# Turning the operands of two index query projections: weights stationary, all 288 tokens moving

## What was changed

For items 1 and 2 the weights are stationary (128 columns at a time) and all 288 tokens move. Each item fills four banks, one for each 128 columns; the result has columns on partitions, as `qiT` wants it. The strips, the fold, the item's transposes and the row's transpose fall away for these two items. ScalarE copies each of the four banks to `qiT` and to a strip for the samples, and then lays out `qiTs` from that strip. TensorE waits for normed tokens a quarter at a time in item 1, and for the evacuation of banks that item 1 and item 2 share. Semaphores `h_sum` and `h_add` of the later stages are renamed and counted from an offset.

```diff
@@ @@
         NITEM = len(ITEMS)
         N_OUT, N_MQ = ITEM_OF["out", 0], ITEM_OF["mq", 0]
+        TURNED = [n for n in range(N_OUT) if ITEMS[n][:2] in {("in", 7), ("in", 8)}]
+        TILE_BANKS = {1: (3, 4, 5, 1), 2: (0, 2, 1, 5), 10: (0, 1, 2, 3), 11: (4, 0, 1, 2)}
+        TILES_BEFORE = {1: 0, 2: 4, N_OUT: 8}
+        TILES, ADDED = 3 * len(TURNED), TILES_BEFORE[N_OUT]
+        def tiles_out(n, j):
...
         INSIDE[2, 5] = [("index_weights", 0)]
-        INSIDE[3, 3] = [("row", 1)]
...
-        INSIDE[4, 3] = [("row", 2)]
...
-        FOLDED = [n for n in range(NITEM) if ITEMS[n][0] == "in"]
+        FOLDED = [n for n in range(NITEM) if ITEMS[n][0] == "in" and n not in TURNED]
...
                     if q == 0 and 8 < n < N_OUT:
                         pe.wait_ge(S("part"), FOLDED.index(n - 1) + 1)
+                    if q == 0 and n == 3:
+                        pe.wait_ge(S("acc_out"), 3)
...
+            def turned_products(n):
+                if n >= 2:
+                    pe.wait_ge(S("acc_out"), n - 1)
+                for q in range(4):
+                    m = ring_n[0]
+                    pe.wait_ge(S(f"ring_in{m % NSLOT}"), 16 * (m // NSLOT))
+                    if n == 1:
+                        pe.wait_ge(S("n_laid"), 4 * q + 4)
+                    for j in range(4):
+                        if q == 0:
+                            if (n, j) == (2, 2):
+                                pe.wait_ge(S("acc_out"), 2)
+                        for k in range(4):
+                            kt = 4 * q + k
+                            last = mm(PS[:, TILE_BANKS[n][j], 0:NT], slot(m)[:, k, 128 * j:128 * j + 128], nT[:, kt, :],
+                                      start=kt == 0, stop=kt == KT - 1)
+                        if q == 3 and j < 3:
+                            last.then_inc(S("tile_done"), 1)
+                        if j == 3:
+                            last.then_inc(S("ring_free"), 1)
+                            ring_n[0] += 1
+                            if q == (n == 1) and n - 1 in FOLDED:
+                                fold(n - 1)
+                        for what, i in INSIDE.get((n, 4 * q + j), []):
+                            inside[what](i)
...
             def index_pair(i):
 
                 if i == 0:
-                    pe.wait_ge(S("misc_free"), misc[0] - 1)
+                    pe.wait_ge(S("acc_out"), 3)
                 t, pair = i // 4, i % 4
...
             def index_new(_):
 
+                pe.wait_ge(S("tile_out"), tiles_out(2, 3))
                 bank = group()
...
-                products(n)
+                if n in TURNED:
+                    turned_products(n)
+                else:
+                    products(n)
...
+            def evacuate_tile(n, j):
+                c, b = ITEMS[n][1], n % 2
+                bank = TILE_BANKS[n][j]
+                if j < 3:
+                    act.wait_ge(S("tile_done"), 3 * TURNED.index(n) + j + 1)
+                else:
+                    act.wait_ge(S("ring_free"), 4 * (n + 1))
+                if n == 2 and j == 0:
+                    act.wait_ge(S("stored_in9"), 16 * READERS["in", 9])
+                A(qiT[:, 4 * (c - 7) + j, :], PS[:, bank, 0:T], ACT.Copy)
+                last = A(natS[:, b * 128 + R * j:b * 128 + R * j + R], PS[:, bank, T:NT], ACT.Copy)
+                last.then_inc(S("tile_out" if j < 3 else "acc_out"), 1)
+            def index_rows(n):
+                act.wait_ge(S("acc_out"), n + 1)
+                c, b = ITEMS[n][1], n % 2
+                strip = natS[:, b * 128:b * 128 + 128].rearrange("p (j b q) -> p j b q", j=4, b=8)
+                for half in range(2):
+                    for to in range(2):
+                        x = qiTs[64 * to:64 * to + 64, :, 32 * half + 16 * (c - 7):32 * half + 16 * (c - 7) + 16]
+                        last = A(x.rearrange("p b (j q) -> p j b q", j=4), strip[64 * half:64 * half + 64], ACT.Copy)
+                last.then_inc(S("tile_out"), 1)
...
-                if c in (7, 8):
-                    for half in range(2):
-                        for to in range(2):
-                            x = qiTs[64 * to:64 * to + 64, :, 32 * half + 16 * (c - 7):32 * half + 16 * (c - 7) + 16]
-                            last = A(x.rearrange("p b (j q) -> p j b q", j=4), strip[64 * half:64 * half + 64], ACT.Copy)
-                    gave(last)
-                elif c in (4, 5):
...
                 for kt in range(KT):
+                    if n in TURNED and n < N_OUT - 2 and kt >= 12:
+                        evacuate_tile(n, kt - 12)
                     for what, i in INSIDE.get((n, kt), []):
                         inside[what](i)
-                evacuate(n)
+                if n in TURNED and n >= N_OUT - 2:
+                    for j in range(4):
+                        evacuate_tile(n, j)
+                elif n in TURNED:
+                    index_rows(n)
+                elif n not in TURNED:
+                    evacuate(n)
                 for what in AFTER[n]:
```

More of the change, by code:

```diff
@@ L250, in decode_step @@
         N_OUT, N_MQ = ITEM_OF["out", 0], ITEM_OF["mq", 0]
+        TURNED = [n for n in range(N_OUT) if ITEMS[n][:2] in {("in", 7), ("in", 8)}]
[3 more added lines that the diff above has]
+        def tiles_out(n, j):
+            return TILES_BEFORE[n] + j + 1
         GROUPS = {("in", 7): 2, ("in", 8): 2, ("in", 6): 1, ("in", 4): 2, ("in", 5): 2,
                   ("in", 0): 2, ("in", 1): 2, ("mk", 0): 2}
-        AFTER = {n: ([("item", n - 1)] if ITEMS[n - 1][:2] in GROUPS else []) for n in range(1, N_OUT)}
+        AFTER = {n: ([("item", n - 1)] if ITEMS[n - 1][:2] in GROUPS and n - 1 not in TURNED else []) for n in range(1, N_OUT)}
         AFTER[0] = []
@@ L1108, in _ @@
                         if c and q == 0:
-                            pe.wait_ge(S("h_add"), 4 * (c - 1) + j + 1)
+                            pe.wait_ge(S("tile_out"), ADDED + 4 * (c - 1) + j + 1)
                         last = turned(N_OUT + c, q, j, None, mixT)
                         if q == 3 and j < 3:
-                            last.then_inc(S("h_sum"), 1)
+                            last.then_inc(S("tile_done"), 1)
                     last.then_inc(S("ring_free"), 1)
@@ L1134, in query_sums @@
                     .then_inc(S("q_sums"), 1)
-            pe.wait_ge(S("h_add"), 16)
+            pe.wait_ge(S("tile_out"), ADDED + KT)
             for q in range(4):
@@ L1257, in _ @@
                     if c:
-                        pe.wait_ge(S("h_add"), KT + 4 * (c - 1) + j + 1)
+                        pe.wait_ge(S("tile_out"), ADDED + KT + 4 * (c - 1) + j + 1)
                     last = turned(N_MQ + 1 + c, 0, j, None, moT, 1)
                     if j < 3:
-                        last.then_inc(S("h_sum"), 1)
+                        last.then_inc(S("tile_done"), 1)
                     if c and j == 1:
@@ L1703, in item_layout @@
                 rows = {"mk": lambda: mkTv,
-                        "in": lambda: (qiT[:, 4 * (c - 7):4 * (c - 7) + 4, :] if c in (7, 8) else
-                                       qT[:, 4 * (c - 4):4 * (c - 4) + 4, :] if c in (4, 5) else
+                        "in": lambda: (qT[:, 4 * (c - 4):4 * (c - 4) + 4, :] if c in (4, 5) else
                                        mixT[:, 4 * c:4 * c + 4, 0:T])}[kind]()
@@ L1718, in row_layout @@
                 strip = bank[:, 0:128].rearrange("p (j b q) -> p j b q", j=4, b=8)
-                if c in (7, 8):
-                    for half in range(2):
-                        for to in range(2):
-                            x = qiTs[64 * to:64 * to + 64, :, 32 * half + 16 * (c - 7):32 * half + 16 * (c - 7) + 16]
-                            last = A(x.rearrange("p b (j q) -> p j b q", j=4), strip[64 * half:64 * half + 64], ACT.Copy)
-                    gave(last)
-                elif c in (4, 5):
+                if c in (4, 5):
                     kv = c - 4
@@ L1932, in _ @@
             for k in range(KT):
-                act.wait_ge(S("h_add"), k + 1)
+                act.wait_ge(S("tile_out"), ADDED + k + 1)
                 A(nT[:, k, :], hT1[:, k, :], ACT.Copy, scale=gcol[:, 16 + k:17 + k]).then_inc(S("h_laid"), 1)
@@ L1989, in _ @@
             for k in range(KT):
-                act.wait_ge(S("h_add"), KT + k + 1)
+                act.wait_ge(S("tile_out"), ADDED + KT + k + 1)
                 A(nT2[:, k, :], hT2[:, k, :], ACT.Copy, scale=gcol[:, 32 + k:33 + k]).then_inc(S("h_laid"), 1)
@@ L2327, in _ @@
                 if k % 4 < 3:
-                    dve.wait_ge(S("h_sum"), k // 4 * 3 + k % 4 + 1)
+                    dve.wait_ge(S("tile_done"), TILES + k // 4 * 3 + k % 4 + 1)
                 else:
                     dve.wait_ge(S("ring_free"), 4 * (N_OUT + k // 4 + 1))
-                TT(hT1[:, k, :], hT1[:, k, :], PS[:, k % 4, 0:NT], ALU.add).then_inc(S("h_add"), 1)
-                dve.wait_ge(S("h_add"), k + 1)
```

(8 more changed lines are left out.)

## What the kernel has to compute

```python
p = jnp.einsum('btd,dc->btc', n, w_in)          # n: normed tokens
a_u, a_v, b_q, b_k, b_v, i_q, i_k, i_w = jnp.split(p, offs, axis=-1)
...
def indexer_scores(qi, wi, ki):
    s = jnp.einsum('bqhd,bld->bqhl', qi, ki).astype(jnp.float32) * (IDX_DIM ** -0.5)
    return jnp.einsum('bqh,bqhl->bql', wi.astype(jnp.float32), jax.nn.relu(s))
...
_, sel = lax.top_k(sc, topk)
return h + hier_moe(rms_norm(h, norm_ffn), ...)
```

## Where the time went without the edit

| what | value |
|---|---|
| time, median of 3 runs | 1191.45 us (1188.49 to 1192.59) |
| span of the profiled execution | 1188.1 us |
| TensorE matmul (PE) busy | 1125.9 us, 95% of the span |
| TensorE weight load (PEld) busy | 553.3 us, 47% |
| VectorE (DVE) busy | 472.4 us, 40% |
| ScalarE (ACT) busy | 186.9 us, 16% |
| chain that ended last, by engine | PE 83%, DVE 8%, DMA 5%, ACT 2% |
| granted TensorE clock, 40 slices | 9 tenths or more of full speed in 38 of 40, 7 in the other two, both near the end |

### One profiled run, no edit

One profiled execution on the slowest core, in us unless ns is written; L12 is line 12 of the kernel. 1 busy time (PEld: TensorE's weight loads), 2 busy tenths in 40 slices (PEclk: granted clock), 3 DMA queues, 4 the chain that ended last, 5 costly groups with the idle time before them and its releaser, 6 DMA issues.

```text
span 1188.1 us, 14251 instructions
## 1 busy us (share of the span) xinstructions
PE 1125.9 (95%) x5980; PEld 553.3 (47%) x5980; DVE 472.4 (40%) x976; ACT 186.9 (16%) x400; POOL 51.8 (4%) x65
## 2 busy tenths in 40 slices
PE   7999999999999998999998999999999999869984
PEld 5334343444444455777776673333333333333331
DVE  5000167499476552111124465233333333312342
ACT  2102332101222343000023331000000000000010
POOL 0000200100000023000000000000000000000001
PEclk9999999999999999999999999999999999979997
DMA  9833743655343277654456559999999999999996
GB/s 299 305 121 109 197 137 121 235 177 177 106 140 111 75 316 283 259 147 142 142 177 269 228 218 378 390 423 427 426 427 427 425 426 428 428 425 427 427 426 235
DMA packets 71757, 327.77 MB, mean 276 GB/s; under 512 B 14314, under 2 KB 18186, under 8 KB 55212
## 3 DMA queue, kind: packets, MB, share of 16 engines
q1 hardware_dynamic: 55536, 282.65, 60.9%
q0 software_dynamic: 8176, 37.22, 8.2%
q10 hardware_dynamic: 7980, 6.99, 2.4%
HBM read 318.45 MB, written 11.02 MB: 277 GB/s over the span
## 4 chain that ended last, share of the span: by engine, by line
PE 83%; DVE 8%; DMA 5%; ACT 2%; issue 1%; POOL 0%; SPq 0%; DVEq 0%; POOLq 0%; ACTq 0%
PE PS L760 21%; PE PS L1096 16%; PE PS L1375 13%; PE PS L1453 7%; PE PS L1334 5%; PE PS L733 3%; DMA ring<-in_w_up 3%; PE PS L1382 2%; DVE X L2174 2%; DVE top L2173 2%; PE PS L1438 1%; PE PS L1338 1%; PE PS L1446 1%; DMA ring<-in_cache_v,ids 1%; DMA out<-X 1%
## 5 line engine op out<-in xcount | busy, mean ns | idle before, releaser
L760 PE MATMUL PS<-ring,NC 128*128 128x512 f32 x704 | 320.8, 597 | 0.0
L760 PEld LDWEIGHTS PS<-ring,NC 128*128 128x128 f32 x704 | 127.4, 190 | 142.1 <-issue 139.7
L1096 PE MATMUL PS<-NC,ring 128*128 128x288 f32 x768 | 189.9, 407 | 1.6 <-DVE X L2331 0.5
L1375 PE MATMUL PS<-ring,NC 128*64 128x512 f32 x560 | 163.7, 605 | 7.4 <-DMA ring<-in_w_up 7.4
L1096 PEld LDWEIGHTS PS<-NC,ring 128*128 128x128 f32 x768 | 144.6, 190 | 42.3 <-issue 1.7
L2526 DVE TENSOR_TENSOR X<-X,PS 128x1024 f32<-128x1024 f32 x56 | 68.4, 1221 | 125.4 <-PE PS L1334 125.3
L1375 PEld LDWEIGHTS PS<-ring,NC 128*64 128x64 f32 x560 | 46.2, 138 | 101.2 <-issue 100.3
L1334 PE MATMUL PS<-XNN,NC 64*128 64x512 f32 x224 | 63.4, 643 | 2.8 <-DVE X L2526 1.3
L2014 ACT ACTIVATE NC<-PS,small 64x512 f32<-64x512 f32 x11 | 7.5, 680 | 289.1 <-PE PS L1375 255.0
L2331 DVE TENSOR_TENSOR X<-X,PS 128x288 f32<-128x288 f32 x16 | 7.3, 454 | 113.9 <-PE PS L1096 113.9
L2211 DVE SCALAR_TENSOR_TENSOR X<-XNN,wiP,X 128x128 f32<-128x128 f32 (+1 forms) x32 | 13.4, 418 | 82.8 <-ACT XNN L1740 82.0
(11 more groups left out here) (474 smaller groups left out, 1176.5 us busy)
## 6 DMA issues: line engine op xcount, KB each, us to landing
ring<-in_w_gate SPq DMA_DIRECT2D x27, 2048.0 KB, 19.4
ring<-in_w_up SPq DMA_DIRECT2D x21, 2048.0 KB, 15.4
ring<-in_w_in SPq DMA_DIRECT2D x36, 1024.0 KB, 5.0
ring<-in_w_down SPq DMA_DIRECT2D x14, 2048.0 KB, 18.1
ring<-in_w_out SPq DMA_DIRECT2D x16, 1024.0 KB, 5.1
nine<-in_w_down SPq DMA_DIRECT2D x6, 2048.0 KB, 21.6
NC<-in_w_up SPq DMA_DIRECT2D x5, 2048.0 KB, 18.4
XNN<-in_w_gate SPq DMA_DIRECT2D x5, 2048.0 KB, 19.4
```

The source lines that it names most:

```text
L760: last = mm(acc(n, t)[:, 0:width], lhs[:, kt, t * 128:(t + 1) * 128], slot(m)[:, k, 0:width], start=kt == 0, stop=kt == KT - 1)
L1096: last = mm(PS[:, j, 0:NT], slot(m)[:, k, 128 * j:128 * j + 128], src[:, kt, :], start=kt == 0, stop=kt == width * 4 - 1)
L1375: last = mm(PS[64 * half:64 * half + 64, 2, :], x[:, kt % 8, kt // 8, :], weights[half][:, kt % 8, :], start=kt == 0, stop=kt == KT - 1)
```

## Expected

TensorE was taken to bound the changed stretch; 2.3 (products' form) + 2.0 (transposes) + 0.8 (folds and rows) = 5.1 us, less 0.3 for seams, gave 1191.45 - 4.8 = 1186.7 us, range 1183.5 to 1190.5.

## Measured

Run time went down by 0.50%.

The kernel with both index query projections turned took 1184.79 us, median of 7 runs (1184.30 to 1187.42), against 1191.45 us in the same comparison (also 7 runs, 1188.49 to 1192.59). The ratio of the two kernels, taken over all these runs, is 0.9950 with a 95% interval of 0.9933 to 0.9966, which is 6.0 us faster (4.1 to 8.0); the two medians alone lie 6.7 us apart. The forecast was 1186.7 us, in a range of 1183.5 to 1190.5. The profiled executions took 1188.1 us and 1183.0 us, 5.1 us apart.

A forecast was written before the change was run, and what follows sets the result against it.

The forecast's parts named there:

- What bounds that stretch: Items 1 to 4: TensorE's own instructions set the price, almost without a gap at full clock, with no waits for weights.
- The products' form: Items 1 and 2: 128 records at 243 ns make 31.1 us an item instead of 32.2, saving 2.3 us for both.
- The strongest way to slower: Weight loads show between 288-column products, 10% slower; copies hold up item 2: about 1195 us; over 0.3% slower given 0.04.
- Copies and banks: Turned items: ScalarE copies hide behind products; new bank waits end about an item's quarter before they are needed.
- Transposes, folds and rows: Removed from the chain for both items: transposes 2.0 us, folds and the row's transpose 0.8 us.
- seams: New seams in the changed stretch: 0.3 us taken off the summed gain of 5.1 us.
- a late loss: At the 32.50 us expert weight load: if that stream keeps its own pace, gain becomes waiting, time stays near 1190 us.

## Afterwards

### Why the prediction was right

The main cause: turning the two projections took 4.6 us of TensorE's own time out of a stretch in which TensorE never waits. After the change the fifth item's (item 4's) products start at 125.39 us instead of 130.02, and the kernel is 6.0 us faster (ratio 0.9950, 0.9933 to 0.9966; 5.1 us between the two profiled executions). Of the 4.6 us the new form of the products gave about 2.2 us, the transposes and folds that fell away the rest.

- **What bounds that stretch.** I took TensorE to be the bound through the first items at the full clock. The trace bears it out: between 24 and 100 us TensorE is busy without a gap in both kernels, at a granted clock of 1.00. With the small matmuls of both items put back as work that nobody reads, item 4's start moved back by 3.0 us and the ratio rose from 0.9950 to 0.9981 (0.9965 to 0.9998), with ScalarE's work and the bank order left as in the new kernel.
- **The products' form.** I expected a turned item to take 31.1 us where the old one took 32.2, 2.3 us for both. From the first product of item 1 to the first work behind item 2 the old kernel takes 65.13 us (23.49 to 88.62) and the new one 62.76 (23.57 to 86.33). The difference of 2.37 us contains one fold of 0.22 us, so the form gave 2.15 us, of which 0.15 us is a shorter fold of the item before (0.36 us on the chain became 0.21). The price came from the output projection's 243 ns a record; here the chain shows 15.52 us for 64, 243 ns again. Moving 288 columns instead of 512 cuts a record from 441 ns (7.06 us for 16) to 243 ns but doubles their number: a quarter's products grew from 7.06 to 7.76 us, and its 1.00 us of strips went, which leaves up to 0.3 us for each of eight quarters. All products and strips of the two items together fell from 64.3 to 62.3 us.
- **The strongest way to slower** was weight loads that show between the shorter products. They don't: each takes 190 ns, within the 243 ns of a record, and their group idles 13.3 us in all. The Trainium skill ("TensorE: Matmul & The Clock Gate", "Step-by-step: what each phase is for") says that the next tile's weights load while the current matmul runs; the trace agrees, with 20.1 us more of weight loads and a TensorE that was busy 5.4 us less.
- **Copies and banks.** I took the copies on ScalarE to hide behind products and the new waits for banks to end about a quarter of an item (7.8 us) before they matter. None shows as a wait of TensorE. The last copies of the first and of the second turned item end at 55.37 and 86.84 us, and TensorE needs their banks at about 58.7 and 93.2 us: the slack is 3.4 and 6.4 us, less than I reckoned, but enough.
- **Transposes, folds and rows.** I expected 2.0 us for the transposes and 0.8 us for folds and rows. Put back as such, the same number of instructions took 1.34 and 1.49 us on the chain, 2.8 us together: the size was right. The two parts, 2.2 and 2.8 us, sum to 5.0 us, and 4.63 us are seen at item 4; I had taken off 0.3 us for seams. The row's transpose of the second item stands inside the fifth and isn't yet in that figure; behind it the lead is 4.70 us (133.67 against 138.37).
- **Adding up by items.** With only the first projection turned, item 4 started 2.3 us earlier than in the old kernel and the ratio was 0.9968 (0.9953 to 0.9983). The stage of index scores doesn't need both to be turned for the first to pay.
- **Whether the end follows.** I gave a chance to a late loss, since the chain passes through a 32.5 us load of expert weights, and TensorE waits there for 7.4 us in the old kernel. Little was lost there: the first load of up weights into the ring, and that very load, are issued 5.4 us earlier in the new kernel, since the sync engine's waits in that stage are nearly all for TensorE to free a slot; the load then took 0.6 us longer (33.08 us against 32.50), TensorE waited 7.9 us, and 4.8 us of the lead were left behind it. Two runs show both sides. Some 12 us of TensorE work without a reader, added ahead of items 3 and 4, made the kernel 12.5 us slower than the change alone (ratio 1.0055, 1.0033 to 1.0077; 10.3 us between the profiled executions). And 4.6 us of transposes put in front of that wait cost nothing measurable (ratio 0.9952, 0.9935 to 0.9969), while the wait fell from 7.85 to 2.02 us. Work beside that wait is hidden, but the stream of loads as a whole moves as TensorE moves. It doesn't do so to the microsecond: between 700 and 1030 us the DMA engines are busy all the time (share 1.00, 419 GB/s), and in the execution with the late transposes, whose load was issued 1.2 us ahead of the first one's, it landed 1.0 us behind.

What stays open is the difference between the 4.6 us at item 4 and the 6.0 us of the timed runs. The interval (4.1 to 8.0) holds both, so it may be nothing. In the profiled pair the lead was 3.2 us at the output projection, 5.4 us at the first expert, 4.8 us behind the long load and 5.1 us at the end; the first two swings (1.4 us lost, 2.2 us won) fall where short half-clock stretches lie in one kernel and not in the other. The timed runs point to the clock too. Of the 26 recorded runs of the old kernel in the session of the experiments, 8 had a mean granted clock of 0.981 or more, and their spans average 1187.6 us; the other 18 average 1190.8. All 7 runs of the new kernel had such a clock, and their spans average 1183.3 us, so at like clocks the two are 4.4 us apart. In that same session 23 of the 33 runs of the four kernels with one or both projections turned had such a clock. Whether the change makes the half-clock stretches rarer, and by what, was not shown.

### What to carry to other kernels

When two forms of a product cost nearly the same on TensorE, decide by what each form leaves to be done after it: here the products gave 2.2 us and the transposes and folds that were no longer needed 2.8 us. Price the new form from a stage of the same kernel that already runs it; here 243 ns a record held to the nanosecond. Ask of a wait for loads not only how long it is but what releases the loads: if it is the engine that you speed up, an early gain passes through, while 4.6 us of work added inside the wait cost nothing measurable.

### What the runs showed of the hardware

A 128x128 float32 transpose has a mean duration of 280 ns in the rows (16 of them between 40 and 185 us in the kernel before), but eight of them add 1.02 us to the chain, 128 ns each, and forty took 4.58 us, 115 ns each. The Trainium skill ("TensorE: Matmul & The Clock Gate", "Part 4: PE-mode transpose") gives about 275 ns for one in bf16 in a kernel's context, which agrees with the duration in the rows; what a run of them costs the chain is less than half of it.

The clock fell to half (0.50 to 0.52 granted) in stretches of a few us, at other places in otherwise like executions: near 645 and 704 us in the kernel before, at 462 us in the one after, where TensorE had just waited 1.94 us for gathered rows. The kernel before waited 2.09 us at the same spot and kept its full clock there, and a second execution of the same code as the kernel after waited 1.76 us and kept it too, as did the kernel with the small matmuls put back fourfold, after 2.16 us. With them put back once TensorE waited 2.17 us there, and with one projection turned 1.90 us, and the 32 matmuls behind the wait took 3.43 and 3.49 us instead of 1.93, so the length of that wait doesn't tell the two cases apart. One such stretch costs 1.3 to 1.6 us at this place. From the output projection's start to the first expert the kernel before took 249.2 us with two such stretches, and the kernel after 247.1 us with none. A difference of 1 to 2 us between two profiles of a kernel like this one should be looked for there first.
